# The gated input of a convolution moves from the first stage into the attention stage, and the convolution is packed by position phase

## The edit

The gated input is computed in the attention stage instead of the first one: atoms CI, after the last projection, with weights and transposed x loaded again. The sigmoid is made of exp, ln and exp. The result is stored to DRAM sorted by position phase (position modulo 4) and loaded back with 32 channels x 4 phases on the partitions. A weight block of the convolution then holds, for 32 channels, all pairs of input and output phase, so that 9 products of 256 columns do what 31 shifted products did. The channel sums are first added on GpSimd, then one float32 product per 1024 positions. The output goes to DRAM by phase, and GpSimd puts it in order of position for the output projection. RATE goes from 1.17 to 1.0.

```diff
-RATE = 1.17
+RATE = 1.0
...
-    cost = dict(QK=1.73, VV=0.87, TT=0.22, CV=1.73, CM=1.75, CQ=1.75)
+    cost = dict(QK=1.73, VV=0.87, TT=0.22, CI=1.73, CV=0.98, CM=0.9)
...
-    for tg in range(8):
-        atoms += [("CV", (2 * tg + cc, part)) for cc in range(2) for part in range(4)] + [("CM", tg), ("CQ", tg)]
+    atoms += [("CI", (n, part)) for n in range(16) for part in range(2)]
+    for x in range(16):
+        atoms += [("CV", (x, 0)), ("CV", (x, 1))]
+        if x % 4 == 1 and x > 1:
+            atoms.append(("CM", x // 4 - 1))
+    atoms.append(("CM", 3))
...
+            if n == 15:
+                later.extend([[4, ("ldu", 0)], [9, ("lduin", 0)]])
...
+            if x == 95:
+                later.extend([[1, ("wci", 0)], [1, ("ldg", 0)], [1, ("ldg", 1)], [6, ("wciin", 0)]])
...
+                        i = e.matmul(bank(turn_bank[("CI", x)]), lhsT=winf[:, dc, c0:c0 + 128], rhs=xg[g % 2][:, :, dc, :],
+                                     start=(dc == 0), stop=(dc == 7))
...
-                    for j in range(8 * part, min(31, 8 * part + 8)):
-                        i = e.matmul(bank(turn_bank[("CV", n)]), lhsT=dg[:, cc, j, :], rhs=uTb[:, cc, tg * 512 + 1 + j: tg * 512 + 513 + j],
-                                     start=(j == 0), stop=(j == 30))
+                    for k in range(9):
+                        i = e.matmul(bank(turn_bank[("CV", n)])[:, part * 256: part * 256 + 256],
+                                     lhsT=dg[:, G, 4 * k:4 * k + 4, :].rearrange("p a b -> p (a b)"),
+                                     rhs=uP[:, G, tg * 256 + k: tg * 256 + k + 256], start=(k == 0), stop=(k == 8))
...
+                    e.matmul(bank(turn_bank[("CM", x)]), lhsT=onesf[:], rhs=sm[:], start=True, stop=True).then_inc(b_mean, 1)
...
+                elif kind == "g2":
+                    g_ = sgt[x % 2][:]
+                    e.wait_ge(a_sg, x + 1)
+                    e.activation(out=g_, in_=g_, func=AF.Exp, scale=-1.0).then_inc(a_sig, 1)
+                    e.wait_ge(a_sig, 3 * x + 1)
+                    e.activation(out=g_, in_=g_, func=AF.Ln, bias=oneT[:], scale=1.0).then_inc(a_sig, 1)
+                    e.wait_ge(a_sig, 3 * x + 2)
+                    e.activation(out=g_, in_=g_, func=AF.Exp, scale=-1.0).then_inc(a_sig, 1)
...
+            def by_position(j):
+
+                g, k = divmod(j, 4)
+                e.wait_ge(l_mxc[g % 2], 32 * (g // 2 + 1))
+                if j >= 3:
+                    e.wait_ge(d_mf, ring[("A", (j - 3, 1))] + 1)
+                e.tensor_copy(out=mx[j % 3][:, 6:8, :].rearrange("p c (m q) -> p c m q", q=4),
+                              in_=mxc[g % 2][:, :, :, 32 * k:32 * k + 32].rearrange("p c q m -> p c m q")).then_inc(d_pm, 1)
```

More of the change, by code:

```diff
@@ L93, in may @@
             return False
-        if kind == "CV" and ("tt", 95) not in said:
+        if kind == "CV" and x[1] == 0:
+            n = x[0]
+            if ("lduin", 0) not in said or (n >= 2 and ("cs", n - 2 if (n - 2) % 4 else n - 1) not in said):
+                return False
+            if n >= 6 and ("c4", n - 6) not in said:
+                return False
+        if kind == "CI" and (("tt", 95) not in said or ("wciin", 0) not in said):
             return False
-        if kind == "CM" and (("cv", 2 * x + 1) not in said or (x and ("c6", 2 * x - 1) not in said)):
+        if kind == "CM" and (("cs", 4 * x + 3) not in said or (x and ("c6", 4 * x - 1) not in said)):
             return False
@@ L120, in emit @@
         if kind == "CM":
[L121 to L124, removed]
+            later.extend([[1, ("c1", x)], [1, ("c2", 2 * x)], [2, ("c2", 2 * x + 1)], [2, ("c3", x)]])
+            for i, n in enumerate((3, 4, 6, 7)):
+                later.extend([[n, ("c4", 4 * x + i)], [n + 1, ("c5", 4 * x + i)], [n + 2, ("c6", 4 * x + i)]])
     def tick():
@@ L129, in tick @@
             it[0] = it[0] - 1
-        for it in [it for it in later if it[0] <= 0 and it[1][0] in ("vv", "tt", "vst", "qst", "ldx")]:
+        for it in [it for it in later if it[0] <= 0 and it[1][0] in ("vv", "tt", "g1", "vst", "qst", "ldx")]:
             later.remove(it)
@@ L319, in build @@
             winf = sb(su, "p_winf", [128, 8, 768], BF16)
-            xs = [sb(su, "p_xs%d" % i, [128, 8, 128], BF16) for i in range(4)]
+            xs = sb(su, "p_xs", [128, 4, 8, 128], BF16)
             qk = [sb(su, "p_qk%d" % i, [128, 512], BF16) for i in range(2)]
             vt = [sb(su, "p_vt%d" % i, [128, 2, 192], BF16) for i in range(4)]
+            with contextlib.ExitStack() as sg_:
+                sgt = [sb(sg_, "g_sg%d" % i, [128, 512], F32) for i in range(2)]
+                ust = [sb(sg_, "g_us%d" % i, [128, 2, 4, 128], BF16) for i in range(2)]
             qs = [sb(su, "p_qs%d" % i, [128, 4, 512], BF16) for i in range(2)]
@@ L337, in build @@
                 xT = [sb(sa, "a_xT%d" % i, [128, 4, 8, 128], BF16) for i in range(2)]
-                sgt = [sb(sa, "a_sg%d" % i, [128, 512], F32) for i in range(2)]
+                wt = sb(sa, "a_wt", [128, WTW], F32)
+                cmask = sb(sa, "a_cmask", [128, 32], F32)
+                mbase = sb(sa, "a_mbase", [128, 256], BF16)
+            xg = [xs, sb(su, "c_xg", [128, 4, 8, 128], BF16)]
             qt = [sb(su, "c_qt%d" % i, [128, S], BF16) for i in range(2)]
@@ L352, in build @@
             mx = [sb(sd, "d_mx%d" % i, [128, 8, 128], BF16) for i in range(3)]
+            mxc = [sb(sd, "d_mxc%d" % i, [128, 2, 4, 128], BF16) for i in range(2)]
             xr = [sb(sd, "d_xr%d" % i, [128, D], F32) for i in range(2)]
@@ L526, in pe_front @@
                     pe_tt(e, T - 1)
[L527 to L544, removed]
             pe_tt(e, 31)
         def wait_front(e):
-            e.wait_ge(a_cvv, 16)
-            e.wait_ge(a_sig, 16)
-            e.wait_ge(a_u, 16)
+            e.wait_ge(a_vev, 32)
             e.wait_ge(a_qkev, 64)
+            e.wait_ge(c_dg, 8)
             for s_ in l_xst:
@@ L627, in pe_fused @@
                     pe_tt(e, x)
+                elif kind == "CI":
+                    n, part = x
+                    g, cc = divmod(n, 2)
+                    wait_turn(e, ("CI", x))
+                    e.wait_ge(l_xg[g % 2], 16 * (g // 2 + 1))
+                    for dc in range(8):
+                        if n == 0 and part == 0:
+                            e.wait_ge(l_winc[dc], 16)
+                        c0 = cc * 128 + (0 if part else 256)
+                        i = e.matmul(bank(turn_bank[("CI", x)]), lhsT=winf[:, dc, c0:c0 + 128], rhs=xg[g % 2][:, :, dc, :],
+                                     start=(dc == 0), stop=(dc == 7))
+                    i.then_inc(a_ci, 1)
                 elif kind == "CV":
                     n, part = x
-                    tg, cc = divmod(n, 2)
+                    tg, G = n // 4, 2 * (n % 4) + part
                     if part == 0:
@@ L641, in pe_fused @@
                     wait_turn(e, ("CM", x))
[L642 to L651, removed]
+                    e.wait_ge(b_ac, 8 * x + 8)
+                    e.matmul(bank(turn_bank[("CM", x)]), lhsT=onesf[:], rhs=sm[:], start=True, stop=True).then_inc(b_mean, 1)
         def wait_fused(e):
@@ L744, in act_front @@
                 act_qk(e, T)
[L745 to L751, removed]
         def chunk_of(k):
@@ L800, in act_fused @@
                             e.wait_ge(s_, 32 * 12)
-                    if x >= 4:
-                        e.wait_ge(b_n1, x - 3)
-                    b = bank(turn_bank[("CV", x)])
-                    e.activation(out=cva[x % 4][:], in_=b, func=AF.Identity, bias=pp[:, 62 + cc:63 + cc], scale=1.0).then_inc(b_cva, 1)
-                    if x >= 2:
-                        e.wait_ge(b_msq, tg)
-                    e.activation(out=sq[cc][:], in_=b, func=AF.Square, bias=pp[:, 62 + cc:63 + cc], scale=1.0).then_inc(b_sq, 1)
+                    if x >= 6:
+                        e.wait_ge(b_nx, 4 * (x - 6) + 3)
+                    for h in range(2):
+                        G = 2 * (x % 4) + h
+                        e.activation(out=cva[x % 6][:, h * 256:h * 256 + 256], in_=bank(turn_bank[("CV", x)])[:, h * 256:h * 256 + 256],
+                                     func=AF.Identity, bias=pp[:, CB + G:CB + G + 1], scale=1.0).then_inc(b_cva, 1)
+                    if x >= 2:
+                        e.wait_ge(b_ac, ac_no(x - 2))
+                    for h in range(2):
+                        G = 2 * (x % 4) + h
+                        e.activation(out=sq[x % 2][:, h * 256:h * 256 + 256], in_=bank(turn_bank[("CV", x)])[:, h * 256:h * 256 + 256],
+                                     func=AF.Square, bias=pp[:, CB + G:CB + G + 1], scale=1.0).then_inc(b_sq, 1)
                 elif kind == "c1":
@@ L975, in dve_front @@
                     dve_tt(e, T - 1)
-                if T % 4 == 3:
-                    g = T // 4
-                    for cc in range(2):
-                        n = 2 * g + cc
```

(97 more changed lines are left out.)

194 lines of the change are left out of this document (122 added, 72 removed).

## The computation

```python
proj = x @ w_in                      # q, k, v (768 each), c_val, c_gate (256 each)
...                                  # rope; three dilated windows, merged by their log-sum-exp
u = (c_val + b_glu[:256]) * jax.nn.sigmoid(c_gate + b_glu[256:])
u = depthwise_conv(u, conv_w, conv_b)            # 31 taps over positions
u = jax.nn.silu(layer_norm(u, conv_ln_g, conv_ln_b))
x = layer_norm(ALPHA * x + concat([attn, u]) @ w_out)
x = layer_norm(ALPHA * x + conv_gated_mlp(x))    # d_ff 2816, 3-tap convolution on the gate
```

## The kernel as it stood

| | |
|---|---|
| time, median of 3 runs | 2162.24 us (2156.91 to 2162.57) |
| the profiled execution | 2166.22 us, span of the slowest core 2164.7 us |
| spans of the 8 cores | 2128.0 to 2164.7 us |
| busy TensorE (PE) | 1923.5 us, 89% |
| busy VectorE (DVE), ScalarE (ACT), GpSimd (POOL) | 1146.9, 868.6, 424.8 us |
| chain that ended last | PE 68%, DVE 9%, issue 8%, ACT 6%, DMA 5% |
| DMA | 311.24 MB, mean 144 GB/s |

### Its profile

One profiled execution on the slowest core, in us unless ns is written; L12 is line 12 of the kernel. 1 busy time (PEld: TensorE's weight loads), 2 busy tenths in 40 slices (PEclk: granted clock), 3 DMA queues, 4 the chain that ended last, 5 costly groups with the idle time before them and its releaser, 6 DMA issues.

```text
span 2164.7 us, 43718 instructions; the slowest of 8 cores (2128.0 to 2164.7 us)
## 1 busy us (share of the span) xinstructions
PE 1923.5 (89%) x15296; PEld 1150.0 (53%) x15296; DVE 1146.9 (53%) x2089; ACT 868.6 (40%) x1245; POOL 424.8 (20%) x745
## 2 busy tenths in 40 slices
PE   5898799698998998883599999999999999999996
PEld 3454466365664655462255555555546555565562
DVE  4454456266654554452365564755646656465552
ACT  3332355365656776672133232332323323233230
POOL 9200310503113040402301202102021020210202
PEclk9999999799999999975699999999999999999998
DMA  8873885955936253236753553535535345353441
GB/s 191 203 208 101 220 163 170 127 168 136 194 105 118 63 69 113 57 68 127 192 165 126 175 174 122 177 131 168 183 122 174 134 158 193 113 177 117 149 141 59
DMA packets 240295, 311.24 MB, mean 144 GB/s; under 512 B 140752, under 2 KB 177744, under 8 KB 238416
## 3 DMA queue, kind: packets, MB, share of 16 engines
q1 hardware_dynamic: 170032, 249.70, 37.6%
q0 software_dynamic: 70048, 58.73, 14.2%
HBM read 261.19 MB, written 83.89 MB: 159 GB/s over the span
## 4 chain that ended last, share of the span: by engine, by line
PE 68%; DVE 9%; issue 8%; ACT 6%; DMA 5%; SPq 2%; POOL 1%; DVEq 0%; ACTq 0%; POOLq 0%
PE ps L718 14%; PE ps L701 10%; PE ps L707 10%; PE ps L484 8%; PE ps L579 5%; PE ps L679 5%; PE ps L636 4%; PE ps L619 2%; PE ps L491 2%; DVE d_tt L1082 2%; DVE d_aT L1041 2%; DVE d_y L1063 2%; PE ps L603 2%; DMA d_mx<-mixTd 2%; PE ps L615 2%
## 5 line engine op out<-in xcount | busy, mean ns | idle before, releaser
L707 PE MATMUL ps<-d_x1T,d_wb 128*128 128x512 bf16 x1408 | 336.0, 380 | 27.1 <-DVE d_aT L1041 27.1
L701 PE MATMUL ps<-d_x1T,d_wb 128*128 128x258 bf16 x2816 | 346.0, 274 | 1.3 <-POOL d_x1T L1207 1.3
L857 ACT ACTIVATE d_tt<-ps,s_pp 128x512 f32<-128x512 f32 x176 | 136.8, 777 | 499.6 <-PE ps L701 499.6
L701 PEld LDWEIGHTS ps<-d_x1T,d_wb 128*128 128x128 bf16 x2816 | 275.2, 98 | 73.2 <-issue 1.5
L718 PE MATMUL ps<-d_wfo_b,d_aT 128*128 128x512 bf16 x1408 | 305.2, 379 | 0.0
L1155 POOL TENSOR_TENSOR c_pw<-c_pw,s_m 128x768 bf16<-128x768 bf16 x72 | 121.5, 1701 | 690.0 <-ACT c_pw L779 689.8
L1082 DVE SCALAR_TENSOR_TENSOR d_tt<-ps,s_pp,d_tt 128x512 f32<-128x512 f32 x176 | 131.9, 749 | 193.5 <-ACT d_tt L857 193.5
L718 PEld LDWEIGHTS ps<-d_wfo_b,d_aT 128*128 128x128 bf16 x1408 | 137.7, 98 | 166.2
L707 PEld LDWEIGHTS ps<-d_x1T,d_wb 128*128 128x128 bf16 x1408 | 131.2, 97 | 171.4 <-issue 34.8
L992 DVE TENSOR_TENSOR c_pt<-c_pt,s_m 128x1024 bf16<-128x1024 bf16 (+1 forms) x192 | 127.9, 666 | 146.9 <-ACT c_pt L779 145.7
L579 PE MATMUL ps<-c_qt,c_kt 64*128 64x64 bf16 (+3 forms) x1992 | 174.0, 229 | 21.2 <-ACT c_pt L779 14.9
(11 more groups left out here) (129 smaller groups left out, 2538.1 us busy)
## 6 DMA issues: line engine op xcount, KB each, us to landing
d_wb<-wfis SPq DMA_DIRECT2D x176, 512.0 KB, 4.4
a_xf<-x SPq DMA_DIRECT2D x32, 512.0 KB, 5.9
p_xs<-xTd SPq DMA_DIRECT2D x64, 256.0 KB, 4.6
d_xr<-x SPq DMA_DIRECT2D x32, 512.0 KB, 7.1
x1d<-d_y POOLq DMA_DIRECT2D x32, 512.0 KB, 5.8
d_x1r<-x1d SPq DMA_DIRECT2D x32, 512.0 KB, 4.0
out<-d_y POOLq DMA_DIRECT2D x32, 512.0 KB, 3.9
wfis<-w_fi POOLq DMA_DIRECT2D x44, 256.0 KB, 8.3
```

The source lines that it names most:

```text
L701: i = e.matmul(bank(2 * (n % 2) + half, 258), lhsT=w[:, dc, 0:128], rhs=x1Ts[:, dc, half * 256: half * 256 + 258], start=(dc == 0), stop=( ...
L707: i = e.matmul(bank(4 + n % 2), lhsT=w[:, dc, 128:256], rhs=x1Ts[:, dc, 1:513], start=(dc == 0), stop=(dc == 7))
L857: e.activation(out=tt_[n % 3][:], in_=AP(ps, (n % 2) * 1024 + 1, [[4096, 128], [512, 2], [1, 256]]), func=AF.Identity, scale=pp[:, 72 + c ...
```

## Expected

The prediction took TensorE as the busiest engine in the first stage and counted mainly its work in attention, allowing for ScalarE waits: 2162 - 48 (first stage) - 35 (attention) + 5 (change of stages) = 2084 us, range 2045 to 2125.

## On the chip

The edit cost 0.57% of the run time.

The changed kernel takes 2174.16 us (median of 5 runs, 2172.98 to 2222.18) against 2162.39 us before in the same series: the ratio of the two is 1.0057, with a 95% interval of 1.0039 to 1.0074. It is 0.6% slower. Times of the profiled executions: 2174.27 us, with a span of 2172.7 us on the slowest core. Both kernels had executions with one die at a lower clock; the ratio leaves them out.

What follows compares the result with a forecast made beforehand.

Steps and rivals of the forecast that it cites:

- the sum for the attention stage: Attention stage: old convolution and mean products leave, moved and packed products enter; TensorE has 58 us less, 35 us gained.
- the deduction: Attention stage: 23 us of TensorE's 58 us not gained, because ScalarE, already busy, gets the three-step sigmoid and denser normalization.
- The first stage: First stage: removing the gated input's products saves about 60 us of TensorE; 48 us taken, between bounds 41 and 60.
- The change of stages: Change from attention to the next stage: extra loads and the GpSimd copy, queued behind 22 weight loads, cost 5 us more.
- The other side: Attention's end: loads delay the convolution past the last step, about 60 us exposed, about 2186 us; chance of slower 0.07.

## Review

### Why the prediction was wrong

**The time.** 2084 us was forecast and 2174 us measured; the range ended at 2125 us. The chance given to slower was 0.07.

**The main cause of the measured outcome** is the attention stage. It was to get 35 us shorter and got 38 us longer: from its first exp to the store of its last output 751 us before and 789 us after on the profiled cores, which eats the 36 us that the first stage gives there. Over all eight cores it is the same: first exp to exp 287 took 736 us before and 776 us after (medians). The convolution's elementwise work on ScalarE, VectorE and GpSimd now stands in 43 steps of the attention instead of some 118, and the steps wait for it. With that work cut to a few columns and every product of TensorE kept, the kernel took 0.9871 of the kernel before instead of 1.0057: 40 us, and the 59 steps in which the convolution lies took 154.3 us instead of 194.8.

**The step that failed** is the sum for the attention stage: 58 us less on TensorE, of which 35 us were taken as gained. Both terms were wrong. TensorE's busy time in the stage fell by 29 us, not 58 (661 to 632 us): the moved products took 68.5 us instead of 60, the packed convolution 43.0 instead of 35 (a product of 256 columns 0.149 us instead of 0.123), the sums 7.3 instead of 4, and by difference everything else in the stage took some 9 us longer, at a clock of 0.88 instead of 0.93. The larger error is the deduction. The forecast named ScalarE's load and the normalization packed into fewer steps, and took 23 us off for them; instead of 35 us gained, 38 us were lost. It treated the stage as bound by TensorE. But a step without filling goes through its own chain. From the chain of waits of the kernel after, at the end of the attention where nothing fills in:

```profile
968.43 0.60 ACT c_rd L816
969.77 1.03 ACT c_pt L808
970.94 0.60 PE ps L605 x6
971.54 0.58 PE ps L645 x12
972.26 0.60 ACT c_rd L816
973.60 1.03 ACT c_pt L808
```

Two steps take 3.83 us there (969.77 to 973.60), though 1.18 us of the chain is TensorE. Before, 124 us of long convolution products and 33 us of float32 ones were spread over some 118 steps, and ScalarE (64 us) and VectorE (60 us) did the evictions and the normalization meanwhile. The schedule deals out fillers by what they cost TensorE, so the packed convolution, with 43 and 7 us of products, was through in 43 steps, and its elementwise work with it: 66 us of ScalarE, 73 us of VectorE and 42 us that are new on GpSimd. The 59 steps from the start of the packed convolution to the end of the attention became 52 us longer than before with 52 us more of VectorE in them; with the elementwise work narrow they were 11 us longer with 13 us more of VectorE. Scores waited 11.3 us for exp in these steps before and 46.6 us after. With the convolution's products done twice, 30.3 us more of TensorE, the steps took only 10.7 us longer (the whole kernel some 16 us): TensorE is for the most part not what they wait for.

**Density or amount.** Whether the elementwise work costs so much because it stands densely, or because the steps cannot hide it at any density, is not shown. With the convolution spread over twice as many steps the kernel was 1.2% slower still, but its filling rate was raised in the same run, and the loss lay ahead of the convolution; the 59 steps themselves took 180.6 us instead of 194.8 with half of the convolution's products left in them. Nor is it one part: narrow normalization alone gave 20.2 us in those steps (0.6% of the time), narrow sums on GpSimd 9.8 us (nothing that the time shows), which leaves 10.5 us for the evictions and the rest.

**The first stage** was sized at 48 us between bounds of 41 and 60; it gave about 43 us on six cores and 36 us on the profiled one. TensorE's work left as forecast, and the transfers were no limit at 210 GB/s: the stretch from 60 to 120 us moved 243 GB/s. But with the gated products gone TensorE waits for VectorE instead: from 60 to 200 us on the profiled cores its waits for VectorE's tiles came to 12.3 us before and 35.7 us after. And on two of eight cores, the profiled one among them, one add on VectorE took 13.38 us (15.82 on the other) instead of 0.29 us, until GpSimd's eight products for the convolution's weights were through; the forecast had no term for it.

**The change of stages** was sized at 5 us more and measured 5.3 us (from the store of the last attention output to the end, 1171.0 us before and 1176.3 us after).

**The other side** was named as a convolution delayed by loads until it runs on after the attention, with 2186 us. The time is near that, the way is another: the last normalization is scheduled 16 steps before the attention's end. It slowed the attention from within. Loads do show as standstills, 16 us without a score at the moved products and 8.8 us at the first convolution product; without the weights' transfer the first was 10 us shorter, but the time was 1.0069 of before, no gain that can be seen.

**What stays open.** With all elementwise work narrow the attention stage is still only about 5 us shorter than before (first exp to exp 287, 738.5 against 743.4 us on the profiled cores), with 31 us less for TensorE to do. The two standstills, and the fixed length of short instructions (ScalarE's eviction of 4 columns took 259 ns against 469 ns for 256), may be part of it; the rest was not isolated. Nor was the lower clock separated from the waits that come with it, or ScalarE's part from VectorE's.

### What to carry to other kernels

Before taking TensorE work out of a place where it fills in between steps of something else, read what that filling hides: list the ScalarE and VectorE instructions that run beside it, and a step without any filling. If the bare step is bound by its own chain, as here at 1.9 us, products saved there need not be time saved, and elementwise work can come on top: here 40 us came back when it was cut. A schedule that deals out fillers by their TensorE time alone pushes their elementwise work into fewer steps when the products shrink; let the cost of a filler count its ScalarE and VectorE time too, or shrink that work with the products. The first was tried here only together with a higher filling rate, and the kernel got slower, so it is not shown to help. And look at all cores before calling one core's standstill the cause.

### What the runs showed of the hardware

An instruction on VectorE that reads two SBUF tiles waited here while GpSimd worked on SBUF tiles. Whether it got in between two of GpSimd's instructions differed from core to core. On the profiled core it stood from 26.38 to 39.76 us, until eight GpSimd products of 2.1 us each, run back to back, were through at 39.61 us. On core 0 three such adds came through between the same products in 1.25, 1.96 and 2.07 us, and none of the six cores where it got in shows more than 2.3 us. Over the seven kernels with this first stage the add was held to the end on 25 of 56 cores, for 12.4 to 16.3 us. An instruction just ahead of it that reads one input from PSUM took its usual 0.21 us. In the convolution's steps the same shows as 1137 ns against 683 ns for a product of two SBUF tiles, and 675 against 678 ns for one that reads PSUM.

The Trainium skill, SBUF — State Buffer, section "SBUF: two separate sides", says that VectorE with two SBUF inputs and GpSimd share a port pair as an exclusive lock, held by whichever started first for the whole instruction. The trace agrees that the loser is blocked, and adds that between back-to-back instructions of GpSimd the lock may pass to VectorE, as on six cores, or stay with GpSimd through the whole row, as on two.

The granted clock of TensorE was lower where its work was thinner: 0.84 before and 0.74 after in the steps from exp 228 to 287, 0.62 between 890 and 940 us, and 0.79 again with the products doubled. It is a mean of the two levels of 1.2 and 2.4 GHz; from 920 to 940 us it stood at the lower one (0.50), with TensorE busy for 13.9 of the 20 us. The products that were left got slower with it, 313 ns for one of 256 columns against 289 ns with twice as many.
